# Weighting and adding fetched token rows in a two-layer decoder trunk: from one VectorE operation a step to two GpSimd operations a step

## The diff under test

`mix` is taken out of VectorE's program, with `MIX_AT`, and put into GpSimd's, behind the fetches. There it has two operations: `tensor_scalar` multiplies `mix_rows[t][c]` by the gate in place, and, after a wait on the new semaphore `row_weighted`, `tensor_tensor` adds it to `r_tok`. The steps 0 and 1 stand behind the four fetches of tiles 0 and 1 and before the two of tile 2; the steps 2 to 5 stand behind those. The waits of ScalarE and VectorE for `rows_mixed` are unchanged.

```diff
+        row_weighted = sem("row_weighted")
...
-        MIX_AT = [13, 15, 18, 21, 29, 31]
...
-            def mix(n):
-
-                t, c = n // 2, n % 2
-                rows = TILE_ROWS[t]
-                dve.wait_ge(mix_rows_in[t], 32)
-                if n:
-                    dve.wait_ge(rows_mixed, n)
-                else:
-                    dve.wait_ge(r_start, TT)
-                V.scalar_tensor_tensor(out=r_tok[0:rows, t, :], in0=mix_rows[t][c][0:rows, :],
-                                       scalar=col[0:rows, 4 + c, t:t + 1], in1=r_tok[0:rows, t, :], op0=ALU.mult,
-                                       op1=ALU.add).then_inc(rows_mixed, 1)
...
-                        if after == "hold" and not tabled:
-                            if p in MIX_AT:
-                                mix(MIX_AT.index(p))
...
+                    def mix(n):
+
+                        t, c = n // 2, n % 2
+                        rows = TILE_ROWS[t]
+                        pool.wait_ge(mix_rows_in[t], 32)
+                        if n:
+                            pool.wait_ge(rows_mixed, n)
+                        else:
+                            pool.wait_ge(r_start, TT)
+                        G.tensor_scalar(mix_rows[t][c][0:rows, :], mix_rows[t][c][0:rows, :], col[0:rows, 4 + c, t:t + 1],
+                                        None, ALU.mult).then_inc(row_weighted, 1)
+                        pool.wait_ge(row_weighted, n + 1)
+                        G.tensor_tensor(r_tok[0:rows, t, :], r_tok[0:rows, t, :], mix_rows[t][c][0:rows, :],
+                                        ALU.add).then_inc(rows_mixed, 1)
+
                     for t in range(TT):
                         if t == 2:
+                            mix(0)
+                            mix(1)
                             pool.wait_ge(rows_mixed, 2)
                         rows = TILE_ROWS[t]
                         for c in range(2):
                             fetch(mix_rows[t][c][0:rows, :], token_row[0:rows, c, t:t + 1], mix_rows_in[t],
                                   TT * P + TABLED * W)
+                    for n in range(2, 2 * TT):
+                        mix(n)
```

## The program it belongs to

```python
logits = (h @ w_router).astype(jnp.float32)
top_logit, top_e = lax.top_k(logits, TOP_K)          # TOP_K = 2
gates = jax.nn.softmax(top_logit, axis=-1)
...
for each token t, each of its two experts e, with gate g:     (1024 -> 3584 -> 1024)
    f[t] += g * ((silu(h[t] @ w_gate[e]) * (h[t] @ w_up[e])) @ w_down[e])
h = layer_norm(ALPHA * h + f, ln_ffn_g, ln_ffn_b)
```

## Baseline

| | |
|---|---|
| Median of three runs | 1467.26 us |
| The profiled execution's own time | 1467.18 us |
| Its span in the profile | 1465.4 us |
| TensorE busy | 1450.3 us, 99% |
| VectorE busy | 1226.9 us, 84% |
| ScalarE busy | 963.1 us, 66% |
| GpSimd busy | 119.4 us, 8% |
| Granted TensorE clock, mean | 0.999 |

### Profiler output for the unedited kernel

The page is one execution under the profiler, slowest core; times in us unless marked ns, Lnnn a source line. Parts: engine busy times, 40 slices in busy tenths (PEclk is TensorE's granted clock), DMA queues, the critical chain, the costliest instruction groups (busy, mean ns, idle before and its releaser), DMA issues.

```text
span 1465.4 us, 20248 instructions
## 1 busy us (share of the span) xinstructions
PE 1450.3 (99%) x7805; PEld 1258.0 (86%) x7805; DVE 1226.9 (84%) x1208; ACT 963.1 (66%) x912; POOL 119.4 (8%) x131
## 2 busy tenths in 40 slices
PE   9999999999999999999999999999999999999998
PEld 8979999999997788888888888888888888788887
DVE  7987555555698899998999888898889899999886
ACT  5755333334475677777777777777777777777774
POOL 3522000000024000001000001000000102200000
PEclk9999999999999999999999999999999999999999
DMA  9736544454353699999999999999999999999991
GB/s 352 163 123 206 172 150 167 152 174 166 105 138 133 231 372 400 362 390 391 394 378 380 367 392 369 407 355 380 375 368 385 392 386 397 402 370 358 383 370 67
DMA packets 68601, 440.48 MB, mean 301 GB/s; under 512 B 9568, under 2 KB 13600, under 8 KB 17184
## 3 DMA queue, kind: packets, MB, share of 16 engines
q1 hardware_dynamic: 60464, 424.69, 76.6%
q0 software_dynamic: 5120, 13.37, 3.0%
q10 hardware_dynamic: 2928, 1.18, 0.4%
HBM read 432.12 MB, written 7.09 MB: 300 GB/s over the span
## 4 chain that ended last, share of the span: by engine, by line
PE 91%; DVE 5%; issue 1%; ACT 1%; DMA 0%; POOL 0%; DVEq 0%; SPq 0%; ACTq 0%; POOLq 0%
PE bank L952 61%; PE bank L608 22%; PE bank L756 4%; PE bank L990 2%; DVE w_lo L1428 1%; DVE w_lo L2085 1%; DVE work L1634 1%; ACT w_hi L1117 0%; PE bank L935 0%; DMA h<-in_x_t 0%; ACT h_tok_hi L1287 0%; DVE r_tok L2049 0%; PE bank L543 0%; DVE x_lo L1439 0%; PE bank L744 0%
## 5 line engine op out<-in xcount | busy, mean ns | idle before, releaser
L2085 DVE TENSOR_TENSOR w_lo<-ring,w_hi 128x2048 fp32r<-128x2048 f32 x320 | 731.2, 2290 | 79.7 <-ACT w_hi L1353 76.6
L1353 ACT ACTIVATE w_hi<-ring 128x2048 fp32r<-128x2048 f32 x320 | 613.5, 1918 | 163.5 <-PE bank L952 163.3
L952 PE MATMUL bank<-w_hi,x_hi 128*128 128x512 f32 x896 | 354.2, 395 | 1.4 <-DVE w_lo L2085 0.8
L952 PE MATMUL bank<-w_hi,x_lo 128*128 128x512 f32 x896 | 349.3, 390 | 0.0
L952 PE MATMUL bank<-w_lo,x_hi 128*128 128x512 f32 x896 | 348.5, 389 | 0.0
L952 PEld LDWEIGHTS bank<-w_hi,x_hi 128*128 128x128 f32 x896 | 168.3, 188 | 37.0 <-issue 2.2
L952 PEld LDWEIGHTS bank<-w_hi,x_lo 128*128 128x128 f32 x896 | 168.1, 188 | 35.9
L608 PE MATMUL bank<-x_hi,w_hi 128*128 128x290 f32 x656 | 196.4, 299 | 0.5 <-DVE w_lo L1428 0.5
L952 PEld LDWEIGHTS bank<-w_lo,x_hi 128*128 128x128 f32 x896 | 168.4, 188 | 33.1
L608 PE MATMUL bank<-x_lo,w_hi 128*128 128x290 f32 x656 | 195.1, 297 | 0.0
L608 PE MATMUL bank<-x_hi,w_lo 128*128 128x290 f32 x656 | 194.7, 297 | 0.0
(11 more groups left out here) (331 smaller groups left out, 1730.8 us busy)
## 6 DMA issues: line engine op xcount, KB each, us to landing
ring<-in_w_e_gate SPq DMA_DIRECT2D x112, 1024.0 KB, 7.0
ring<-in_w_e_up SPq DMA_DIRECT2D x112, 1024.0 KB, 7.2
ring<-in_w_e_down SPq DMA_DIRECT2D x112, 1024.0 KB, 7.1
ring<-in_w_in SPq DMA_DIRECT2D x15, 1024.0 KB, 4.9
ring<-in_w_ff_gate SPq DMA_DIRECT2D x14, 1024.0 KB, 4.9
ring<-in_w_ff_up SPq DMA_DIRECT2D x14, 1024.0 KB, 4.9
ring<-in_w_ff_down SPq DMA_DIRECT2D x14, 1024.0 KB, 4.9
ring<-in_w_out SPq DMA_DIRECT2D x8, 1024.0 KB, 9.7
```

The lines of the kernel that those rows point to most:

```text
L952: ins = mm(out, x, w[slot][:, columns], start=(first and n == 0), stop=(last and n == 2), skip_group_check=True)
L1353: A(w_hi[(CUT0 + p) % SPLIT][:, :], ring[(START + p) % SLOTS][:, :], ACT.Copy).then_inc(hi_done, 1)
L2085: V.tensor_tensor(w_lo[(CUT0 + p) % SPLIT][:, :], ring[(START + p) % SLOTS][:, :], w_hi[(CUT0 + p) % SPLIT][:, :].bitcast(F32), ALU.subtra ...
```

## Expected

TensorE sets the pace, with VectorE nearly full behind it in the seventh item. Additions +5.4, multiplications +0.3 and relief -0.8 sum to +4.9 us on 1467.18 us; predicted 1472.2 us, range 1468.5 to 1479.5.

## Measured

The edit hardly moved the run time (+0.47%).

The changed kernel took 1474.15 us (six runs, 1473.84 to 1474.22), the kernel before on the same chip 1467.19 us (six runs, 1466.94 to 1467.42): a ratio of 1.0047 with a 95% interval of 1.0037 to 1.0058, 7.0 us slower. Forecast were 1472.2 us, 1468.5 to 1479.5. The direction held, and so did the main mechanism, that `w_lo` is held up while GpSimd reads SBUF; the loss was 7.0 us in place of 4.9, because the terms of the sum were mis-sized, and when GpSimd gets in was in part different from what I had assumed.

A forecast was written before the change was run, and what follows sets the result against it.

The forecast's parts named there:

- The signs that it named: Seventh item: TensorE 4 to 7 us short, waits on `w_lo` 4 us or more, single `w_lo` 3 to 4.5 us.
- That VectorE's relief is worth little: Seventh item: removing six operations of 1.28 us from VectorE gives back at most 0.8 us, TensorE's two waits for `w_lo`.
- The prices of the operations: GpSimd's steps: multiplication 1.04 us, addition 2.23 us (bounds 1.04 to 2.53), one step 3.27 us, all six 19.6 us.
- That `w_lo` is held up while GpSimd reads SBUF: Seventh item: each of GpSimd's twelve operations holds up `w_lo`, which has two SBUF inputs; additions cost 5.4 us, multiplications 0.3.
- When GpSimd gets in: Beside the seventh item's `w_lo`: GpSimd doesn't get in between one `w_lo` and the next; forecast's case +4.9 us, chance 0.50.
- openings: Where GpSimd gets in: VectorE's idle gaps (0.35 to 0.42 us) or its operations with a PSUM operand (0.6 us).
- in turn: Rival, seventh item: GpSimd gets in after every single `w_lo`; +10.0 us, 1477.3 us, range 1475 to 1480, chance 0.28.
- the sixth fetch: Kernel before, issued at 1252.95 beside three `w_lo`: lasted 6.49 us, taken as evidence that GpSimd doesn't enter between `w_lo`.
- The size of TensorE's waiting: Seventh item: 0.9 us per addition, six times 5.4 us; 0.05 us per multiplication, six times 0.3 us.
- lead of 1.1 us: Seventh item: a finished `w_lo` comes about 1.1 us before TensorE needs it, from 5.4 - 4.2 - 0.1.
- gap of 0.4 us: Seventh item: VectorE's idle time before a `w_lo`, 0.35 to 0.42 us, subtracted from an addition's 2.23 us.
- The deadline and the fetches: GpSimd's steps finish before ScalarE's `y_hi` at 1328.69 us; the added wait and tile 2's earlier fetches cost nothing.

The follow-up runs named there:

- the run with the fills: Changed kernel with three GpSimd fills of 128x1024 per step in place of weighting and adding, nothing read from SBUF: 1465.25 us, ratio 0.9987.

## Looking back

### Why the prediction was right, and where its sizes were off

The signs that it named came: in 1209 to 1335 us TensorE was busy for 119.40 of 126.00 us, 6.6 us short; its waits for `w_lo` were 6.5 us in seven pieces; single `w_lo` lasted 4.49 us.

**That VectorE's relief is worth little.** Right in kind, wrong in size: I took TensorE's waits, 0.8 us, for all that the six operations cost. Without them the kernel took 1.9 us less. A wait in that view is the idle time between modelled matmul ends, and the first matmul behind the longer one shows how much that hides:

```profile
1253.56 0.39 PE L952 MATMUL bank<-w_hi,odd_lo 128*128 128x512 f32 x1
1254.45 0.47 PE L952 MATMUL bank<-w_hi,x_hi 128*128 128x512 f32 x1 [0.50 <-DVE w_lo L2085]
```

From start to start are 0.89 us where 0.23 is the pace, so this wait of 0.50 lost 0.66 us. The second loses 0.49 us (start to start 0.71 us). The remaining 0.6 us of the item's 1.8 are in pieces too small to be listed.

**The prices of the operations.** The addition: 2.23 us forecast, 2.34 alone and 2.2 us of holding. The multiplication: 1.04 us forecast from the copy, 2.85 alone, but it holds `w_lo` for less. Under a `w_lo` that had been running since 1233.99 it got in when VectorE went idle at 1236.28, and the next `w_lo` ended at 1239.40, 3.12 us later: 2.27 us of its own and 0.85 of waiting. That it costs next to nothing was forecast (0.3 us for six) and holds without the additions, in nine of ten executions; among the additions it cost 0.9 us, as shown below.

**That `w_lo` is held up while GpSimd reads SBUF.** Right, and shown from both sides: with reading operations up to 4490 ns, with fills never above 2296 ns.

**When GpSimd gets in.** Half wrong. I had it waiting for openings and gave the case "in turn" 0.28. That rested on one row, the sixth fetch of before, and it was the exception. The fourth fetch, 1.97 us from 1224.24 on the earlier trace rows, ended at 1226.2 us, 0.8 us after the end of one `w_lo` with the next right behind it, just as the sixth ended 0.8 us after the opening it had found; in the change the fetch from 1254.57 to 1257.01 us did the same between `w_lo` from 1253.99 and from 1256.19 on, and no `w_lo` was the longer for it.

```profile
1223.12 4.48 DVE L2085 TENSOR_TENSOR w_lo<-ring,w_hi 128x2048 fp32r<-128x2048 f32 x2
```

Multiplications do take openings, and let a boundary between two `w_lo` without a gap pass: the one from 1241.83 on let the boundary at 1243.8 pass and was through only after the operation on PSUM. But in no run here was a multiplication passed over more than once. The last one of the change let the boundary at 1281.0 pass and got in at the next, 1283.2, where VectorE had neither a gap nor an operation on PSUM; the `w_lo` there took 3.12 us:

```profile
1279.10 6.81 POOL L2290 TENSOR_SCALAR x_rows<-x_rows,ybuf 32x1024 f32<-32x1024 f32 x1 [0.17 <-POOL r_tok L2293]
...
1283.20 3.12 DVE L2072 TENSOR_TENSOR w_lo<-ring,w_hi 128x2048 fp32r<-128x2048 f32 x1
```

Additions aren't passed over at all: all six waited for the end of one `w_lo` at most, and without multiplications between them they alternate with it. The change is thus a mixture, each addition in turn and spaced by a multiplication that waits, and its 7.0 us lie between the two forecasts of 4.9 and 10.0 us.

**The size of TensorE's waiting.** This is the mis-sized term: 0.9 us per addition, where all twelve operations together cost 8.9 us, 1.5 us per addition. The step that failed is the reserve of each addition, a lead of 1.1 us everywhere and a gap of 0.4 us on top. In the run with the fills, where nothing holds `w_lo` up, the lead can be read chunk by chunk, as TensorE's first matmul with a chunk less the end of its `w_lo`:

```profile
1241.91 2.29 DVE L2072 TENSOR_TENSOR w_lo<-ring,w_hi 128x2048 fp32r<-128x2048 f32 x1 [0.42 <-ACT w_hi L1353]
1245.49 4.62 DVE L2072 TENSOR_TENSOR w_lo<-ring,w_hi 128x2048 fp32r<-128x2048 f32 x2 [0.69 <-ACT w_hi L1353]
...
1245.61 0.39 PE L952 MATMUL bank<-w_hi,x_hi 128*128 128x512 f32 x1
1248.33 0.39 PE L952 MATMUL bank<-w_hi,odd_hi 128*128 128x512 f32 x1
1251.05 0.39 PE L952 MATMUL bank<-w_hi,odd_hi 128*128 128x512 f32 x1
```

The three leads are 1.41, 0.54 and 0.94 us; over a group of six chunks they are 1.29, 1.41, 0.54, 0.94, 0.86, 0.94 us. Where TensorE waits, 0.05 to 0.15 us are left of a lead, so an addition finds 0.4 to 1.3 us to spend. And five of the six got in at the end of a `w_lo` with no gap behind it. The last column is how much later than in the run with the fills TensorE's first matmul comes, counted from the chunk before:

| Addition from | `w_lo` it held, us | Lead at this place, us | TensorE late by, us |
|---|---|---|---|
| 1239.09 | 4.47 | 1.29 | 0.93 |
| 1248.73 | 4.49 | 0.94 | 1.41 |
| 1261.28 | 4.49 | 1.40 | 0.90 |
| 1268.81 | 4.49 | 0.94 | 1.69 |
| 1276.34 | 4.49 | 0.94 | 1.60 |
| 1285.99 | 3.68 | 0.54 | 0.99 |

The first three are 2.2 us less the lead that can be spent (1.2, 0.8, 1.3 us). Before the fourth and the fifth the lead was gone, taken by a `w_lo` of 2.60 us that a multiplication had held, and VectorE had regained only 2.72 - 2.2 = 0.5 us: 1.7 us. The sixth ran for 0.6 us beside an operation on PSUM and met 0.4 us of lead. Together 7.5 us, against 5.4 forecast. The two `w_lo` of 2.60 us made TensorE late by 0.50 and 0.40 us, against 0.3 us forecast for all multiplications, and 0.5 us are in pieces of 0.13 us or less behind the waits.

The two errors were of opposite sign: 3.2 us more for the additions and multiplications (8.9 for 5.7), 1.1 us more given back (1.9 for 0.8), net 2.1 us. That the measured time lies so near to the forecast is in part the luck of this.

**The deadline and the fetches.** Right: the last addition ended at 1288.6 us, `y_hi` came at 1336.1 us with the same wait for TensorE as before, and tile 2's fetches were issued at 1251.59.

### What to carry to other kernels

Moving work from a nearly full VectorE to an idle GpSimd doesn't take it off VectorE here, since both read SBUF: each GpSimd addition stopped a VectorE operation with two SBUF inputs for 2.2 of its 2.34 us, longer than the 1.28 us of VectorE's own operation for the whole step, and each multiplication for about 0.85 of 2.85 us. What then counts is how far the holds push VectorE behind before it has caught up, against the lead at that place (0.4 to 1.3 us that can be spent, 0.5 us regained per chunk), not their sum: the same additions in pieces of a quarter brought 8.9 us down to 1.1. The same holds for VectorE's own side work, where other places alone won 1.4 us and halves at places apart 2.2 us, without any other engine, so try that first.

### What the runs showed of the hardware

A GpSimd tensor_scalar of 128x1024 with the factor from SBUF takes 2.85 us alone, longer than the tensor_tensor (2.34 us) and than the copy of the same width (1.04 us), yet holds VectorE for about 0.85 us only. A tensor_tensor on GpSimd is granted its turn between two back-to-back `w_lo` (holds of 2.2 us, and of 0.53 us for 256 columns). A tensor_scalar let one such boundary pass (1243.8 and 1281.0 us in the change) and got in at the next, or sooner at a gap or an operation on PSUM. The indirect DMA's preparation got in at such a boundary more than once without a `w_lo` growing longer (1225.4 us before, 1256.3 us in the change), and once let two of them pass (6.49 us). A `w_lo` that began at the end of a fetch, with an operation of GpSimd right behind, was held for longer than by that operation alone: 1.56 us with multiplications only, 2.51 us with additions only (the `w_lo` from 1247.65 on took 4.80 us). Why the grants differ isn't settled by any run here.
